# Differential attention with full-height score products, eleven key blocks summed on VectorE, and projected blocks copied by VectorE ahead of an addition

**Trace summary.** How to read it: one execution, slowest core, us unless ns; L and a number is a source line. 1 busy time by engine, 2 the same in 40 slices (tenths; PEclk the granted TensorE clock), 3 DMA queues, 4 the chain that set the end, 5 groups by cost and what they waited for, 6 DMA issues and landing times.

```text
span 2484.8 us, 40026 instructions; the slowest of 8 cores (2467.8 to 2484.8 us)
## 1 busy us (share of the span) xinstructions
PE 2202.8 (89%) x12283; PEld 1782.9 (72%) x12283; DVE 1337.4 (54%) x2521; ACT 925.1 (37%) x1611; POOL 486.7 (20%) x794
## 2 busy tenths in 40 slices
PE   6999999898888999998988889888988888988893
PEld 5655554477777888788877778777777777777772
DVE  6667777838885443466324344443444444444465
ACT  6577778847765445322011111111111101111155
POOL 1100000004541010001122222222222222222245
PEclk9899999999988999998899999999999999999997
DMA  8200001011103241118799999999999999999997
GB/s 246 60 14 13 26 5 39 1 41 36 34 27 109 70 125 52 55 77 266 236 336 339 335 340 335 336 338 336 338 337 335 337 338 337 333 337 337 337 330 272
DMA packets 106325, 509.15 MB, mean 205 GB/s; under 512 B 15797, under 2 KB 16842, under 8 KB 71754
## 3 DMA queue, kind: packets, MB, share of 16 engines
q0 software_dynamic: 90912, 462.83, 58.6%
q1 hardware_dynamic: 15210, 43.76, 5.3%
HBM read 483.46 MB, written 26.21 MB: 205 GB/s over the span
## 4 chain that ended last, share of the span: by engine, by line
PE 61%; DMA 16%; DVE 11%; issue 7%; ACT 4%; DVEq 1%; POOL 1%; ACTq 0%; SPq 0%; POOLq 0%
PE psum L1832 14%; DMA SR<-w_gate_up 12%; PE psum L1859 7%; PE psum L544 6%; PE psum L416 6%; PE psum L1231 5%; PE psum L531 4%; PE psum L1845 4%; DVE acc L1984 4%; PE psum L1801 2%; PE psum L513 2%; DMA RB<-w_gate_up 2%; PE psum L247 1%; PE psum L1817 1%; PE psum L877 1%
## 5 line engine op out<-in xcount | busy, mean ns | idle before, releaser
L1832 PE MATMUL psum<-RB,SR 128*128 128x256 f32 x3264 | 447.7, 292 | 57.2 <-DMA SR<-w_gate_up 56.6
L1832 PEld LDWEIGHTS psum<-RB,SR 128*128 128x128 f32 x3264 | 422.9, 197 | 89.3 <-issue 82.9
L1967 DVE TENSOR_TENSOR RB<-sgt,psum 128x256 fp32r<-128x256 f32 x256 | 107.7, 421 | 636.7 <-ACT sgt L1907 624.9
L1907 ACT ACTIVATE sgt<-psum 128x256 f32<-128x256 f32 x256 | 98.0, 383 | 854.2 <-PE psum L1832 851.8
L1984 DVE TENSOR_TENSOR acc<-acc,psum 128x512 f32<-128x512 f32 x448 | 286.3, 680 | 0.7 <-PE psum L1859 0.5
L625 ACT ACTIVATE SR<-psum 128x1024 fp32r<-128x1024 f32 x256 | 257.1, 1027 | 74.3 <-PE psum L531 65.3
L1859 PE MATMUL psum<-RB 128*128 128x512 f32 x960 | 270.5, 403 | 13.4 <-DVE RB L1974 10.9
L1768 POOL DMA_DIRECT2D SR<-w_down x204 | 108.8, 533 | 711.2 <-PE psum L1845 679.4
L1845 PE MATMUL psum<-SR,RB 128*128 128x512 f32 x816 | 221.0, 393 | 1.2 <-DVE RB L1967 1.2
L416 PE MATMUL psum<-RA,SR 128*128 128x512 f32 x832 | 212.7, 404 | 3.5 <-DVEq L150 1.8
L667 DVE TENSOR_TENSOR zacc<-zacc,SR 128x1024 f32<-128x1024 f32 x160 | 195.9, 1224 | 36.8 <-ACT SR L625 26.8
(11 more groups left out here) (323 smaller groups left out, 3357.6 us busy)
## 6 DMA issues: line engine op xcount, KB each, us to landing
SR<-w_gate_up POOLq DMA_DIRECT2D x204, 1024.0 KB
SR<-w_down POOLq DMA_DIRECT2D x204, 512.0 KB
RB<-w_gate_up POOLq DMA_DIRECT2D x52, 1024.0 KB, 14.8
RB<-w_down POOLq DMA_DIRECT2D x52, 512.0 KB, 17.3
x<-x SPq DMA_DIRECT2D x16, 512.0 KB, 7.9
SR<-w_hg POOLq DMA_DIRECT2D x16, 512.0 KB, 4.0
kvw<-w_kv POOLq DMA_DIRECT2D x16, 512.0 KB, 4.2
h<-wos SPq DMA_DIRECT2D x16, 512.0 KB, 2.7
```

Of the source, the lines that this page charges most:

```text
L1832: ins = pe.matmul(ps[4 + f % 2][:, h * 256:(h + 1) * 256], wgu_b[i][:, h, j, :], xs3[ex % 2][:, j, :], start=j == 0, stop=j == 7)
```

**Old kernel.**

| what | value |
|---|---|
| time, median of three | 2486.01 us (2480.57 to 2486.51) |
| time of the profiled execution | 2486.35 us |
| span of its slowest core | 2484.8 us |
| spans of the 8 cores | 2467.8 to 2484.8 us |
| TensorE busy | 2202.8 us, 89% |
| VectorE busy | 1337.4 us, 54% |
| ScalarE busy | 925.1 us, 37% |
| mean granted clock of the cores | 0.949 to 0.961 |
| first and last of the 16 attention outputs copied out of PSUM | start at 139.0 and 499.7 us |
| VectorE, 128x1024 copy of such an output | 1.225 us |
| VectorE, a normalization operation of 128x512 | 0.69 to 0.75 us |
| ScalarE, a normalization activation of 128x512 | 0.60 to 0.66 us |

**Reference program.**

```
u = h @ w_in                      # dq, dk, dv are columns of u
q = rope(dq) * 64**-0.5           # (2*4 components, 2048, 64)
k = rope(dk)
p = softmax(q @ k^T)              # for each component
a = p[component 0] - lam * p[component 1]
o = a @ v                         # v: (4 heads, 2048, 128)
o = rms_norm(o, subln_g) * (1 - lambda_init)
```

**Patch.** It has three parts and what they need around them.

- Scores: q of a head is kept twice, once with rows 64 to 127 zero and once with rows 0 to 63 zero. Each of the two score matmuls of a key block now reads all 128 rows of k and one copy of q. GpSimd fills the zero halves, and each copy of a projected q block becomes two half-height copies. More buffers are needed, so v is laid out by head, later heads put q where v of finished heads stood, the input ring has four buffers instead of five, and the small parameters have a tile of their own.
- Sums: VectorE adds 11 blocks (DZ) instead of 13; TensorE makes ones products of the last 5. The release of a ring buffer by the ones products has a semaphore count of its own.
- Order and engines: projected blocks of heads 1 to 3 are copied by VectorE, ahead of the addition of the same step, and no more by ScalarE. The projection matmuls of one block are spread over 5 steps instead of 6. The output of a group is copied in two halves, one for each bank. The steps of the normalization sit at other key blocks, and the two steps of each of its ScalarE parts are apart.

```diff
-        NX = 5
+        NX = 4
         x0 = [x0_t[:, 1024 * i:1024 * (i + 1)] for i in range(NX)]
...
         def ln0_pool(pool):
...
             pool.dma_start(out=Rb(8192, 4096), in_=w_dv_d).then_inc(s_dvw, 16)
-            pool.wait_ge(s_x[4], 16)
+            pool.wait_ge(s_x[3], 16)
             for i in range(2):
...
             pool.dma_start(out=zsel_t[:, :], in_=c_zsel).then_inc(s_zsel, 16)
-            pool.wait_ge(s_x[0], 32)
+            pool.wait_ge(s_x[1], 32)
             qk_w_pool(pool, 1)
             qk_w_pool(pool, 0)
+            lo, hi = slice(0, 64), slice(64, 128)
+            pool.wait_ge(s_const, 16)
+            zero_pool(pool, 1, qT[0][1], lo)
             for r in range(8):
                 pool.wait_ge(s_rope, rope_mults(r))
+                if r in (2, 4, 6):
+                    zero_pool(pool, r // 2 + 1, qT[0][0][:, (r // 2 - 1) * 512:(r // 2) * 512], hi)
                 for o in (0, 64):
...
+
+        def zero_pool(pool, k, t, rows):
+            n = t.shape[-1] // 128
+            pool.tensor_scalar(t[rows, :].rearrange("p (a c) -> p a c", c=128), ident[rows, None, :].broadcast_to([64, n, 128]), 0.0, None, ALU.mult).then_inc(s_zf, 1)
+            pool.wait_ge(s_zf, k)
...
         def transpose4(pe, bank, src, b):
...
-        DZ = 13
+        DZ = 11
         NP = 7
-        qkT = [[Rb(b * 4096 + w * 2048, 2048) for w in range(2)] for b in range(2)]
+        qT = [[Rb(hh % 2 * 4096, 2048), RB[:, o:o + 2048]] for hh, o in enumerate((12288, 10240, 12288, 0))]
+        kT = [Rb(2048 + hh % 2 * 4096, 2048) for hh in range(4)]
         E3 = [Rb(8192 + i * 1024, 1024) for i in range(4)]
...
         wdv = Rb(8192, 4096).rearrange("p (j c) -> p j c", c=512)
-        VTM = RB[:, 0:8192].rearrange("p (a c) -> p a c", c=512)
+        VTM = RB[:, 0:8192].rearrange("p (h a c) -> p h a c", h=4, c=128)
         rot = [RB[:, 14336:16384], rotk_t[:, :]]
...
         def da_pool(pool):
-            for i in range(2, 8):
-                qk_w_pool(pool, i)
+            lo, hi = slice(0, 64), slice(64, 128)
+            zero_pool(pool, 5, qT[0][0][:, 1536:2048], hi)
+            qk_w_pool(pool, 2)
+            qk_w_pool(pool, 3)
+            pool.wait_ge(s_rpj, 8)
+            pool.wait_ge(s_l0t, 32)
+            zero_pool(pool, 6, qT[1][0], hi)
+            zero_pool(pool, 7, qT[1][1], lo)
+            qk_w_pool(pool, 4)
+            qk_w_pool(pool, 5)
+            pool.wait_ge(s_dav, 64)
+            for tb in range(4):
+                zero_pool(pool, tb + 8, qT[3][1][:, tb * 512:(tb + 1) * 512], lo)
+            qk_w_pool(pool, 6)
+            qk_w_pool(pool, 7)
             pool.wait_ge(s_ds, 192)
...
                     for f in range(2):
-                        sp.dma_start(out=qkT[0][w][64 * c + 8 * f:64 * c + 8 * f + 8, cs].bitcast(F32), in_=rot[w][64 * f + 8 * c:64 * f + 8 * c + 8, cs].bitcast(F32)).then_inc(s_rot, 16)
+                        sp.dma_start(out=(kT[0] if w else qT[0][c])[64 * c + 8 * f:64 * c + 8 * f + 8, cs].bitcast(F32), in_=rot[w][64 * f + 8 * c:64 * f + 8 * c + 8, cs].bitcast(F32)).then_inc(s_rot, 16)
             sp.wait_ge(s_rot, 512)
...
             act.wait_ge(s_rope, rope_mults(2 * tb + 1))
-            act.copy(qkT[0][w][:, tb * 512:(tb + 1) * 512], ps[2 + m % 2]).then_inc(s_pjs, 1)
+            cs = slice(tb * 512, (tb + 1) * 512)
+            if w:
+                act.copy(kT[0][:, cs], ps[2 + m % 2]).then_inc(s_pjs, 1)
+            else:
+                act.copy(qT[0][0][0:64, cs], ps[2 + m % 2][0:64, :])
+                act.copy(qT[0][1][64:128, cs], ps[2 + m % 2][64:128, :]).then_inc(s_pjs, 1)
...
         def proj_pe(pe, hh, b, js):
...
         def scores_pe(pe, n):
...
             hh, qb = divmod(g, 4)
-            q, k = qkT[hh % 2]
+            q, k = qT[hh], kT[hh]
+            if n % 16 == 0 and n < 64:
+                pe.wait_ge(s_zf, n // 16 + 2)
+            if n % 64 == 0 and n:
+                pe.wait_ge(s_zf, (7, 7, 11)[n // 64 - 1])
             if n in (0, 4, 8, 12):
...
             for c in range(2):
-                r = slice(64 * c, 64 * c + 64)
-                ins = pe.matmul(ps[2 * (n % 2) + c], k[r, kc * 128:(kc + 1) * 128], q[r, qb * 512:(qb + 1) * 512], start=True, stop=True)
+                ins = pe.matmul(ps[2 * (n % 2) + c], k[:, kc * 128:(kc + 1) * 128], q[c][:, qb * 512:(qb + 1) * 512], start=True, stop=True)
             ins.then_inc(s_ds, 1)
...
         def av_pe(pe, n):
...
             pe.wait_ge(s_de, n + 1)
-            if kc == 0 and g:
-                pe.wait_ge(s_dev, g)
+            for c in range(2):
+                if kc == 0 and g:
+                    pe.wait_ge(s_dev, 2 * g - 1 + c)
+                ins = pe.matmul(ps[4 + c], VTM[:, hh, kc, :], e[:, c * 512:(c + 1) * 512], start=kc == 0, stop=kc == 15)
+            ins.then_inc(s_dav, 1)
             if kc == DZ and g:
-                pe.wait_ge(s_dna, 4 * g)
-            for c in range(2):
-                ins = pe.matmul(ps[4 + c], VTM[:, kc, hh * 128:(hh + 1) * 128], e[:, c * 512:(c + 1) * 512], start=kc == 0, stop=kc == 15)
+                pe.wait_ge(s_dna, 4 * g - 1)
             if kc >= DZ:
...
                     ins = pe.matmul(ps[7], (ones_lo, ones_hi)[c], e[:, c * 512:(c + 1) * 512], start=kc == DZ and c == 0, stop=False)
-            ins.then_inc(s_dav, 1)
+                ins.then_inc(s_dzo, 1)
             if kc == 15:
...
                 b, p = divmod(l, NP)
-                if hh < 3 and b < 8 and p < 6:
-                    proj_pe(pe, hh + 1, b, ((0, 1), (2, 3), (4,), (5,), (6,), (7,))[p])
-                if g and kc in (4, 6):
-                    zinv_pe(pe, g - 1, (kc - 4) // 2)
-                if g and kc == 10:
+                if hh < 3 and b < 8 and p < 5:
+                    proj_pe(pe, hh + 1, b, ((0,), (1, 2), (3, 4), (5, 6), (7,))[p])
+                if g and kc in (2, 4):
+                    zinv_pe(pe, g - 1, (kc - 2) // 2)
+                if g and kc == 8:
                     square_sum_pe(pe, g - 1)
...
+        def rootlog_act(act, g):
+            act.wait_ge(s_dss, g + 1)
+            act.activation(ob, ps[7], AF.Ln, bias=epsc).then_inc(s_dna, 1)
+
         def root_act(act, g):
-            act.wait_ge(s_dss, g + 1)
-            act.activation(ps[7], ps[7], AF.Ln, bias=epsc).then_inc(s_dna, 1)
             act.wait_ge(s_dna, 4 * g + 3)
-            act.activation(ob, ps[7], AF.Exp, scale=-0.5).then_inc(s_dna, 1)
+            act.activation(ob, ob, AF.Exp, scale=-0.5).then_inc(s_dna, 1)
...
         def da_act(act):
...
                     act.wait_ge(s_dav, n - 3)
-                    act.wait_ge(s_dz, (DZ - 1) * g4 + min(max(k4, 1), DZ - 1))
+                    if k4 < DZ:
+                        act.wait_ge(s_dz, (DZ - 1) * g4 + max(k4, 1))
+                    else:
+                        act.wait_ge(s_dzo, DZO0 + (16 - DZ) * g4 + k4 - DZ + 1)
                 act.activation(E3[n % 4], psum[:, 1024 * (n % 2):1024 * (n % 2) + 1024], AF.Exp, scale=0.125).then_inc(s_de, 1)
-                b, p = divmod(l, NP)
-                if hh < 3 and 0 < b <= 8 and p == 0:
-                    proj_act(act, hh + 1, b - 1)
+                if g and kc == 1:
+                    zlog_act(act, g - 1)
                 if g and kc == 2:
                     zinv_act(act, g - 1)
+                if g and kc == 7:
+                    square_act(act, g - 1)
                 if g and kc == 9:
-                    square_act(act, g - 1)
-                if g and kc == 12:
+                    rootlog_act(act, g - 1)
+                if g and kc == 10:
                     root_act(act, g - 1)
+            zlog_act(act, 15)
             zinv_act(act, 15)
...
             v_act(act, 2)
+            rootlog_act(act, 15)
             root_act(act, 15)
...
+
+        def proj_dve(dve, hh, b):
+            cs = slice((b % 4) * 512, (b % 4 + 1) * 512)
+            dve.wait_ge(s_pj, 8 * hh + b + 1)
+            if b >= 4:
+                dve.tensor_copy(kT[hh][:, cs], ps[6]).then_inc(s_pjs, 1)
+                return
+            if hh >= 2 and b == 0:
+                dve.wait_ge(s_dav, 64)
+            dve.tensor_copy(qT[hh][0][0:64, cs], ps[6][0:64, :])
+            dve.tensor_copy(qT[hh][1][64:128, cs], ps[6][64:128, :]).then_inc(s_pjs, 1)
...
         def rope_mult_dve(dve, r):
...
                 dve.wait_ge(s_dnv, 4 * g)
-            dve.tensor_copy(oab, psum[:, 2048:3072]).then_inc(s_dev, 1)
+            dve.tensor_copy(oa, ps[4]).then_inc(s_dev, 1)
+            dve.tensor_copy(ob, ps[5]).then_inc(s_dev, 1)
...
         def first_dve(dve, g):
             dve.wait_ge(s_drb, 2 * g + 1)
-            dve.wait_ge(s_dev, g + 1)
+            dve.wait_ge(s_dev, 2 * g + 1)
             dve.tensor_tensor(oa, oa, ps[7], ALU.mult).then_inc(s_dnv, 1)
...
         def second_dve(dve, g):
             dve.wait_ge(s_drb, 2 * g + 2)
+            dve.wait_ge(s_dev, 2 * g + 2)
```

(35 more changed lines are left out.)

**Outcome.** The kernel needs nearly the same time, 0.41% more.

The changed kernel takes 1.0041 times the time of the kernel before, 95% interval 1.0023 to 1.006: about 10 us more than 2486 us, 2496 us. The prediction was 2461 us, in a range of 2444 to 2479 us, with a chance of 0.87 for faster. The profiled execution took 2492.95 us, with spans of 2481.1 to 2491.3 us. Two of its four executions took 2640 us, with the cores of one die at a lower clock; times here compare executions without that.

What follows compares the result with a forecast made beforehand. TensorE was taken to set the attention's pace before the change, with all three engines close together after it. Savings of 12 x 1.9 + 4 x 1.0 = 27 us, less about 2 us in front, gave 2461 us, range 2444 to 2479.

Steps and rivals of the forecast that it cites:

- What bounds the kernel where the change acts: Differential attention: TensorE sets the pace, busy 93 of 96 us in a stretch with projections, 24.6 us per group.
- The cost of a full-height matmul: TensorE in the attention: about 0.226 us for each 128-row matmul, from ten in a row in 2.43 us.
- a pair with its changes of height: TensorE, one-projection block: 1.32 us, the 64-row score pair and change back holding far more than their concurrent run; full-height 1.13 us.
- ScalarE at 19.6 us in the last head: Last head after the change: ScalarE sets the pace with 16 x 1.03 us and five half-size activations of 0.63 us.
- the largest of three sums: Attention group: TensorE about 22 us with projections, 17.9 us in the last head; ScalarE 19.6 us there; VectorE 19 us.
- mutual waiting: Attention groups: 0.7 us added to a projecting group and 1.5 us to the others, giving 22.7 and 21.1 us.
- Two more key blocks of ones products: TensorE, each group: matmuls rise from 91 to 95 with projections and from 75 to 79 in the last head.
- two additions fewer: VectorE, each group: 10 additions of 1.22 us needed after the change, within 19 us of work in all.
- The copies of projected blocks on VectorE: VectorE, attention groups: about 2 us for projections, within 19 us of work in all.
- The front stage at 2 us: Before the attention: four input buffers and zero fills on GpSimd give back about 2 us of the saving.
- The named way to slower: TensorE waits for VectorE before the five heavy blocks: 25.5 us per group, kernel 2497 us; slower had chance 0.06.
- The clock, expected to stay at 1.00: Attention stretches: the clock was 1.00 before the change and was expected to stay there.

**Why the prediction was wrong.**

The main cause of the outcome: a group of sixteen key blocks is not paced by the engine with the largest sum of work. In its first part, 16.2 of 23.0 us in the second group of the last head, TensorE loses 2.9 us in waits for ScalarE, whose queue stands still behind a normalization step (the square) that waits 1.37 us for VectorE; only in the last five blocks, 6.8 us, is TensorE busy without a pause and sets the pace. TensorE's saving from the full-height scores was real, but only a part of it became time. With the scores put back to 64 rows the changed kernel's groups took 17 us more at full clock; with the full height as the one part of the change that was kept (beside the output copy in two halves), the sum of the fifteen group periods fell from 360.5 to 350.7 us and the kernel took 0.9964 of the time before (0.9943 to 0.9986), 9 us less. The other parts of the change together took those 9.8 us of the groups back and 5.5 us more, for 366.0 us. Two of their costs were measured by themselves in the changed kernel: eleven summed blocks instead of thirteen cost 9.9 us in the groups (16 us in the time), and with the square, the logarithm, the root and the sum of squares one key block later the groups took 15.0 us less. The two overlap: with both together the groups lost 19.5 us, not 24.9 us. A shorter input ring added 3.7 us in front.

- What bounds the kernel where the change acts: TensorE, from 93 of 96 us busy. Half right. A busy share of 97% said that TensorE always had something begun, not that the end of a group moves with it. After the change TensorE is busy 90.6 of 96 us, and a group with projections, whose 95 matmuls need 21.6 us at 0.227 us each, is still 24.9 us.
- The cost of a full-height matmul, 0.226 us, and of a pair with its changes of height: right. Six matmuls take 1.36 us after the change. The Trainium skill, "TensorEngine Tiling (Array Packing)", section "Key Properties", says that changing the tiling mode drains TensorE. The trace is in line with it: before, a block with five matmuls took 1.32 us although its two 64-row score matmuls ran side by side within 0.50 us, and five full-height ones in a row need 1.14 us at 0.227 us each.
- ScalarE at 19.6 us in the last head: the work was sized right, the waits inside its queue were left out. In the second group of the last head, core 0, it waits 2.1 us within the normalization, 1.37 us for VectorE ahead of the square and 0.72 us for TensorE ahead of the logarithm, and the exponentials behind wait with it. With the square one key block later the wait ahead of it was 0.41 us and a group of the last head took 21.4 us for 22.9 us (median of the cores; 22.75 us on the core that kept full clock). The Trainium skill, "PSUM — Partial Sum Buffer", section "Engine vs sequencer instructions", calls the queues of ScalarE and VectorE strict first-in, first-out; this is what the trace shows here, since exponentials with finished scores did not pass the square.
- Taking the largest of three sums and adding 0.7 or 1.5 us of mutual waiting, 22.7 and 21.1 us per group: this is the step that failed. The groups measured 24.9 and 22.9 us. The mutual waiting was put at 0.7 or 1.5 us without a row that shows it. The right account goes by stretches. In the last head 16.2 us go by from the output copy to the last wait of TensorE for ScalarE, 2.9 us of them in such waits; ScalarE is idle for 3.4 us up to its twelfth exponential, and VectorE is at work for 17.0 us in a row. Then come 6.8 us of TensorE alone, five blocks of 1.36 us, in which ScalarE waits 0.33 us a block and VectorE 6.05 us in all. The sums per engine, 17 to 20 us, hide that TensorE waits in the first stretch and the others in the second.
- Two more key blocks of ones products counted as 0.9 us of TensorE's sum, and two additions fewer as a relief of VectorE: the sign of the whole was missed. The matmuls landed in the stretch that TensorE sets, the additions went from an engine that idles about 6 us ahead of the next output copy. With thirteen blocks on VectorE again the time fell from 1.0041 (1.0023 to 1.006) to 0.9976 (0.9963 to 0.9989) of the kernel before.
- The copies of projected blocks on VectorE: no gain and no loss that can be measured (1.0058 of the kernel before with them on ScalarE, 1.0015 to 1.0101, and 1.0041 on VectorE). In the second group of a head a copy lies ahead of the second normalization step, and the group has 26.7 us (25.5 us with the copies on ScalarE, 25.0 to 25.1 us before the change); the first and third groups are longer with the copies on ScalarE.
- The front stage at 2 us: right in direction, 4.7 us in fact for the first exponential (3.5 us for the first output copy). The kernel before with four input buffers started its first exponential 3.7 us later, after a wait of 3.33 us for the fifth tile.
- The named way to slower, 25.5 us per group and 2497 us, came close in its number (24.9 us, 2496 us) and had the right pair of engines, VectorE with 18 us inside the first eleven blocks. Its mechanism was off by one step: TensorE does not wait for VectorE's sum, which in the second group of the last head is ready 6.8 us before it is used (447.2 and 454.0 us); ScalarE's square waits for VectorE, and through its queue the exponentials and then TensorE. It got 0.06 as its chance.
- The clock, expected to stay at 1.00: right up to the last head, not in it. Core 0 kept 1.00, but the seven other cores had one to three stretches of 3 to 4 us at half clock there, where the kernel before had none on any core. Their four last periods sum to 91.6 to 93.9 us, for 91.0 us on core 0. This is a small term, 0.7 us by the median and 2.9 us on core 4, which was the slowest core.

Not settled: how the 17 us of the full height come about on TensorE, why the full height is worth 17 us in the changed order and 9.8 us in the order of before, and why the sum of savings is smaller in the groups with projections; VectorE's copies there are a likely reason, but no run took them and the two other parts away together. The 15.0 us are of a later place for the steps, not of their place before the change, and the time of that kernel, 1.0023 (0.9975 to 1.0071), does not show them by itself.

**What to carry to other kernels.**

Cut a repeated group into the stretches in which one engine after another sets the pace, and add the stretches up; the largest sum of an engine over the whole group is only a floor (here 19.6 us, measured 22.9 us). Before work is moved between engines, look at which one idles where the work would land: two key blocks moved from VectorE, which idled about 6 us at the end of the group, to TensorE, which set the pace there, cost 9.9 us. In an engine's queue, an operation that waits for another engine delays all behind it, so try it one step later than its input needs: here this alone took 15.0 us from the 366.0 us of the groups.

**What was not expected of the hardware.**

In the changed kernel with 64-row scores the granted clock of core 0 fell to half in each of the four groups of head 3; the windows around the first fall (busy us of PE, PEld, DVE, ACT, POOL, granted clock, DMA share, GB/s):

```profile
418.00:436.00 18.00, 16.50 (x63) 8.11 (x61) 12.85 (x14) 13.21 (x16) 0.53 (x1) 1.00 0.33 117
436.00:446.00 10.00, 9.47 (x22) 4.81 (x21) 3.04 (x3) 5.91 (x7) 0.00 (x0) 0.50 0.01 2
446.00:463.00 17.00, 15.46 (x59) 7.52 (x59) 12.66 (x13) 12.31 (x15) 0.00 (x0) 1.00 0.00 0
```

The clock was 1.2 GHz from 436 to 446 us and 2.4 GHz before and after; in head 3 the periods took 27.3 us on core 0 for 23.8 us on cores at full clock. TensorE had been busy 16.5 of the 18 us before, but it had waited 1.50 us for ScalarE until 433.81 us. Six of the eight cores show such groups. The changed kernel has shorter falls on seven cores, such as on core 4 from 443 to 447 us, around the end of a wait of 1.70 us for ScalarE (443.30 us).

The kernel before also mixes 64-row and 128-row matmuls and kept 1.00 in head 3 on every core; its longest wait for ScalarE there is 1.07 us on core 0. With the square one key block later that wait was 0.8 us, and no core had a fall there either. So the falls come with the longer wait for ScalarE, but not on every core that has it (core 0 of the changed kernel waits 1.75 us and keeps 1.00), and what decides between the cores is not shown. A comparison of two kernels by time alone may hold several us of clock.
